# Reordering scores, value products, squares and evictions in a two-layer fp32 transformer kernel

**Profiler page.** One profiled execution on the slowest core, in us unless ns is written; L12 is line 12 of the kernel. 1 busy time (PEld: TensorE's weight loads), 2 busy tenths in 40 slices (PEclk: granted clock), 3 DMA queues, 4 the chain that ended last, 5 costly groups with the idle time before them and its releaser, 6 DMA issues. The chain is left out here.

```text
span 1286.8 us, 16082 instructions
## 1 busy us (share of the span) xinstructions
PE 1270.5 (99%) x5962; PEld 1012.8 (79%) x5962; DVE 854.2 (66%) x1481; ACT 591.4 (46%) x909; POOL 212.7 (17%) x169
## 2 busy tenths in 40 slices
PE   8999999999999999999999999999999999999997
PEld 7777678888888888888888887787778866668886
DVE  6666767898887388738873375788987356652253
ACT  6354776544443134313432365325784356654232
POOL 1323330000000000000000013440005411133551
PEclk9999999999999999999999999999999999999999
DMA  6111111222222222222222231322231210002511
GB/s 239 66 66 66 66 37 62 99 98 98 98 98 98 98 98 98 98 98 98 98 98 98 98 124 74 115 98 99 78 118 67 98 66 34 34 33 99 180 66 66
DMA packets 17483, 116.48 MB, mean 91 GB/s; under 512 B 1936, under 2 KB 2192, under 8 KB 4496
## 3 DMA queue, kind: packets, MB, share of 16 engines
q1 hardware_dynamic: 16272, 108.35, 23.7%
q10 hardware_dynamic: 1152, 7.34, 1.5%
HBM read 111.48 MB, written 4.19 MB: 90 GB/s over the span
## 5 line engine op out<-in xcount | busy, mean ns | idle before, releaser
L336 POOL TENSOR_TENSOR WL<-RAW,WH 128x512 fp32r<-128x512 f32 x156 | 209.4, 1374 | 1050.0 <-ACT WH L928 1050.0
L362 PE MATMUL PG<-XH,WH 128*128 128x512 f32 x928 | 365.6, 394 | 1.6 <-DVE WL L1435 1.6
L363 PE MATMUL PG<-XL,WH 128*128 128x512 f32 x928 | 361.3, 389 | 0.0
L364 PE MATMUL PG<-XH,WL 128*128 128x512 f32 x928 | 361.2, 389 | 0.0
L928 ACT ACTIVATE WH<-RAW 128x2048 fp32r<-128x2048 f32 x99 | 189.5, 1914 | 333.4 <-PE PG L364 213.3
L362 PEld LDWEIGHTS PG<-XH,WH 128*128 128x128 f32 x928 | 174.2, 188 | 43.7 <-issue 6.4
L364 PEld LDWEIGHTS PG<-XH,WL 128*128 128x128 f32 x928 | 174.2, 188 | 36.7
L363 PEld LDWEIGHTS PG<-XL,WH 128*128 128x128 f32 x928 | 174.3, 188 | 36.5 <-issue 1.2
L1392 DVE TENSOR_TENSOR WL<-RAW,WH 128x2048 fp32r<-128x2048 f32 x60 | 137.3, 2288 | 56.0 <-ACT WH L928 55.9
L1131 ACT ACTIVATE Z<-Z 128x512 f32<-128x512 f32 x32 | 20.3, 633 | 164.3 <-DVE Z L1724 164.3
L1708 DVE TENSOR_TENSOR U<-PG,R 128x1024 f32<-128x1024 f32 x32 | 39.1, 1223 | 50.0 <-PE PG L364 46.0
(11 more groups left out here) (325 smaller groups left out, 2100.8 us busy)
## 6 DMA issues: line engine op xcount, KB each, us to landing
RAW<-panels SPq DMA_DIRECT2D x99, 1024.0 KB, 4.8
x_spill<-XT ACTq DMA_DIRECT2D x1, 2048.0 KB, 6.5
XT<-x_spill ACTq DMA_DIRECT2D x1, 2048.0 KB, 7.9
out<-OT SPq DMA_DIRECT2D x8, 256.0 KB, 2.1
XT<-xT ACTq DMA_DIRECT2D x2, 512.0 KB, 5.7
RAW<-panels SPq DMA_DIRECT2D x2, 512.0 KB, 7.1
XT<-xT SPq DMA_DIRECT2D x2, 512.0 KB, 8.7
RGW<-rgw ACTq DMA_DIRECT2D x1, 512.0 KB, 3.5
```

The source lines that it names most:

```text
L336: ins = pool.tensor_tensor(WL[:, s].rearrange("p a b -> p (a b)")[:, piece], RAW[:, s, piece], WH[:, s].rearrange("p a b -> p (a b)")[:, p ...
L362: pe.matmul(o, WH[:, s, c, ms], xh[:, c, :], start=(c == 0), stop=False)
L363: pe.matmul(o, WH[:, s, c, ms], xl[:, c, :], start=False, stop=False)
L364: mm = pe.matmul(o, WL[:, s, c, ms], xh[:, c, :], start=False, stop=(c == DC - 1))
```

**Timings so far.**

| what | value |
|---|---|
| median of 3 runs | 1288.64 us (1288.61 to 1288.66) |
| the profiled execution: its own time / span | 1288.61 / 1286.8 us |
| granted TensorE clock, mean | 0.998 |
| TensorE busy | 1270.5 us (99%), 5962 matmuls |
| VectorE busy | 854.2 us (66%) |
| ScalarE busy | 591.4 us (46%) |
| GpSimd busy | 212.7 us (17%) |

**Computes.**

```python
def first_block(x, ...):
    h = rms_norm(x, attn_pre_g)
    q_a, k_a, v_a, q_b, k_b, v_b = split(h @ w_in)
    y_a = rms_norm(swa_sink_attention(q_a, k_a, v_a, sinks, slopes), swa_out_g)
    y_b = diff_attention(q_b, k_b, v_b, lam, slopes, subln_g, lambda_init)
    x = x + rms_norm(concat([y_a, y_b]) @ w_out, attn_post_g)
    return x + rms_norm(conv_ffn(rms_norm(x, ffn_pre_g), ...), ffn_post_g)

def second_block(x, ...):
    z = rms_norm_2(x, norm_g) @ w_in
    q, c_kv, q_idx, k_idx, w_idx, g_attn, x_rnn, g_rnn, merge = split_cols(z)
    s_idx = sum_j(relu(q_idx[j] @ k_idx.T) * w_idx[j])      # top 128 keys of each token
    y_attn = (sparse_mla_attention(q, c_kv, s_idx, w_uk, w_uv) * silu(g_attn)) @ w_attn_proj
    h = rg_lru(causal_depthwise_conv(x_rnn, conv_w, conv_b), w_a, b_a, w_x, b_x, lam)
    y_rnn = (h * silu(g_rnn)) @ w_rnn_proj
    g_a, g_r = split(sigmoid(merge + b_merge))
    return rms_norm_2(x + (g_a * y_attn + g_r * y_rnn) @ w_out, final_g)
```

**Modification.** The change has six parts. Both score products of a pair of attention units are issued at even steps w (they were issued at odd steps). The windowed value product moves from behind the fill and the transposes of its step to the place right behind the scores, ahead of the fill. The squares of the four windowed outputs are taken together at step 17, ahead of that step's copy, and added in two instructions (three before), and the sum of them on TensorE comes after the transposes of step 19. The sum for the first norm moves from behind the fifth to behind the fourth chunk of panel 1. The relu buffer of the indexer has two slots at another address, and four slots before. In the recurrent stage the convolution of the next group comes before, and the eviction of the merge panel with the low part after it comes behind, the low part of the recurrence output.

```diff
--- before.py
+++ after.py
@@ -152,7 +152,7 @@
 
 
         MD = at("MD", [P, 1152], 166)
-        RLU = at("RLU", [P, 4, S], 171)
+        RLU = at("RLU", [P, 2, S], 191)
         XC = at("XC", [P, 2, 2, S], 171)
         RGT = at("RGT", [P, 4, 2, S], 179)
         M2 = at("M2", [P, 8, S], 171)
@@ -480,7 +480,7 @@
             acc1 = once("n1_acc")
             pe.wait_ge(once("first_lo"), 1)
             one_panel(0, 0, ready=(once("x1_split"), 0), first=True)
-            one_panel(1, 1, inner=(0, 4, lambda: mean_square("n1", [(acc1, 1, SQ1[:, 0, :])])))
+            one_panel(1, 1, quarter_done=lambda: mean_square("n1", [(acc1, 1, SQ1[:, 0, :])]))
             one_panel(2, 0)
 
 
@@ -610,7 +610,7 @@
                 if k == 0:
                     pe.wait_ge(consts, 9)
                     pe.wait_ge(once("v_copied"), 5)
-                    pe.wait_ge(once("mix_acc"), 3)
+                    pe.wait_ge(once("mix_acc"), 1)
                 else:
                     pe.wait_ge(once("mix_r"), k)
                     pe.wait_ge(once("mix_sq"), k + 4)
@@ -637,9 +637,10 @@
             swa_scores(1)
             turn_values(0, 1)
             for w in range(32):
-                for v in (2,) if w == 0 else (w + 2, w + 3) if w % 2 == 1 else ():
-                    if v < 32:
-                        swa_scores(v) if v < 16 else diff_scores(v)
+                for v in (w + 2, w + 3) if w % 2 == 0 and w + 2 < 32 else ():
+                    swa_scores(v) if v < 16 else diff_scores(v)
+                if w < 20 and w % NB == 0 and w >= NB:
+                    swa_pv(w // NB - 1)
                 if w < 23:
                     fill_piece(2 * w + 2)
                     fill_piece(2 * w + 3)
@@ -648,11 +649,11 @@
                     low_piece(2 * (w - 23) + 1)
                 else:
                     high_chunk(4, (0, 1))
+                att_turn(w)
                 if w == 19:
                     mix_sums(0)
-                att_turn(w)
-                if w % NB == 0 and w >= NB:
-                    swa_pv(w // NB - 1) if w <= 16 else diff_pv(w // NB - 5)
+                if w % NB == 0 and w >= 20:
+                    diff_pv(w // NB - 5)
                 if w in (9, 10, 16, 17):
                     t = {9: 1, 10: 2, 16: 3, 17: 4}[w]
                     pe.wait_ge(evac, FIRST["fill1"][0] + (2 if t < 3 else 4))
@@ -1055,9 +1056,10 @@
                     ins = act.activation(dst(m, qb), PX[:, m, 0:(qb + 1) * P].rearrange("p (a b) -> p a b", b=P), ACT.Copy)
                 ins.then_inc(once(pre + "_copied"), 1)
 
-            def mix_square(c):
-                act.wait_ge(once("diff_out") if c >= 4 else once("swa_out"), c - 3 if c >= 4 else c + 1)
-                act.activation(MSQ[:, c, :], MIX[:, c, :], ACT.Square).then_inc(once("mix_sq"), 1)
+            def mix_square(k):
+                act.wait_ge(once("diff_out") if k else once("swa_out"), k if k else 4)
+                for c in range(4) if k == 0 else [3 + k]:
+                    act.activation(MSQ[:, c, :], MIX[:, c, :], ACT.Square).then_inc(once("mix_sq"), 1)
 
             def mix_hi(k, tiles=None):
                 for c in tiles or [3 + k]:
@@ -1079,21 +1081,19 @@
                     hi_ahead(FIRST["out1"][0])
                 if w == 31:
                     hi_ahead(FIRST["out1"][0] + 1)
-                if w in (6, 10, 14):
-                    mix_square((w - 6) // NB)
+                if w >= 17 and w % NB == 1:
+                    mix_square((w - 17) // NB)
                 if w == 31:
                     att_copy(w)
                 if w >= 18 and w % NB == 3:
                     factor("mix", MR[:], 3 if w < 31 else 1, (w - 19) // NB + 1)
                 if w < 31:
                     att_copy(w)
-                if w >= 17 and w % NB == 1:
-                    mix_square((w - 17) // NB + 3)
                 if w >= 25 and w % NB == 1:
                     mix_hi((w - 21) // NB)
                 if w in (9, 10, 16, 17):
                     copy_values({9: 1, 10: 2, 16: 3, 17: 4}[w], 1)
-            mix_square(7)
+            mix_square(4)
             mix_hi(3)
             factor("mix", MR[:], 1, 5)
             mix_hi(4)
@@ -1194,9 +1194,9 @@
                 for u in [4 * v + m for v in IDX_PLACES.get(k, {}).values() for m in range(4)]:
                     n = (u // 8 + 2) * P
                     act.wait_ge(once("idx_s"), u + 1)
-                    if u >= 4:
-                        act.wait_ge(once("idx_acc"), u - 3)
-                    act.activation(RLU[:, u % 4, 0:n], PX[:, u % 4, 0:n], ACT.Relu).then_inc(once("idx_relu"), 1)
+                    if u >= 2:
+                        act.wait_ge(once("idx_acc"), u - 1)
+                    act.activation(RLU[:, u % 2, 0:n], PX[:, u % 4, 0:n], ACT.Relu).then_inc(once("idx_relu"), 1)
                 hi_ahead(p0 + k)
                 if k == 4:
                     act.wait_ge(once("x3_split"), 8)
@@ -1574,12 +1574,6 @@
                     dve.tensor_tensor(XL[:, c, :], MIX[:, c, :], XH[:, c, :].bitcast(F32), ALU.subtract)\
                         .then_inc(once("mix_split"), 1)
 
-            def mix_add(c):
-                dve.wait_ge(once("mix_sq"), c + 1)
-                if c >= 2:
-                    dve.wait_ge(once("mix_acc"), c - 1)
-                dve.tensor_tensor(MSQ[:, 0, :], MSQ[:, 0, :], MSQ[:, c, :], ALU.add).then_inc(once("mix_acc"), 1)
-
             def diff_out(h):
                 dve.wait_ge(once("diff_pv"), h + 1)
                 dve.tensor_copy(MIX[:, 4 + h, :], PX[:, 3, :]).then_inc(once("diff_out"), 1)
@@ -1601,10 +1595,12 @@
                     att_logits(w + 2)
                 if w == 22:
                     mix_lo(0, range(4))
-                if w in (12, 16, 18):
-                    mix_add({12: 1, 16: 2, 18: 3}[w])
                 if w + 1 < 32:
                     att_probs(w + 1)
+                if w == 18:
+                    dve.wait_ge(once("mix_sq"), 4)
+                    link(dve.tensor_tensor(MSQ[:, 0:2, :], MSQ[:, 0:2, :], MSQ[:, 2:4, :], ALU.add))
+                    dve.tensor_tensor(MSQ[:, 0, :], MSQ[:, 0, :], MSQ[:, 1, :], ALU.add).then_inc(once("mix_acc"), 1)
                 if w % NB == 1 and w >= 5:
                     swa_out(w // NB - 1) if w <= 17 else diff_out(w // NB - 5)
                 if w == 20:
@@ -1809,7 +1805,7 @@
 
                     link(dve.tensor_scalar(acc, EC[:, (3 - qb) * P:], 1e29, -3e38, ALU.is_ge, ALU.mult))
                 dve.wait_ge(once("idx_relu"), u + 1)
-                dve.scalar_tensor_tensor(out=acc, in0=RLU[:, u % 4, 0:n], scalar=WX[:, 8 * qb + j:8 * qb + j + 1],
+                dve.scalar_tensor_tensor(out=acc, in0=RLU[:, u % 2, 0:n], scalar=WX[:, 8 * qb + j:8 * qb + j + 1],
                                          in1=acc, op0=ALU.mult, op1=ALU.add).then_inc(once("idx_acc"), 1)
                 dve.wait_ge(once("idx_acc"), u + 1)
 
@@ -1919,17 +1915,18 @@
             def mr_out(t):
                 dve.wait_ge(panel_done, p0 + 2 * t + 2)
                 dve.tensor_tensor(two(GA, t), psum_of(p0 + 1), rr(), ALU.mult).then_inc(evac, 1)
+                lo_ahead(p0 + 2 * t + 1)
 
             for t in range(4):
                 tt = slice(2 * t, 2 * t + 2)
                 xc = XC[:, t % 2]
                 if t >= 1:
                     rg_y(t - 1)
-                    mr_out(t - 1)
-                    rg_lo(t - 1)
-                    lo_ahead(p0 + 2 * t - 1)
                 if t < 3:
                     rg_conv(t + 1)
+                if t >= 1:
+                    rg_lo(t - 1)
+                    mr_out(t - 1)
                 dve.wait_ge(once("rg_conv"), 2 * t + 2)
                 dve.wait_ge(once("rg_ti"), t + 1)
                 dve.scalar_tensor_tensor(out=i_, in0=i_, scalar=1.0, in1=xc, op0=ALU.add, op1=ALU.mult)\
@@ -1956,7 +1953,6 @@
             rg_y(3)
             rg_lo(3)
             mr_out(3)
-            lo_ahead(p0 + 7)
             topk_round()
```

**Forecast.** TensorE, busy for 99% of the span, was taken to bound the kernel. The terms 2.9 + 0.7 + 0.6 + 1.7 = 5.9 us slower gave 1294.4 us, range 1290.5 to 1297.5, with slower at 0.83.

**Outcome.** Run time went up by 1.3%.

The changed kernel takes 1305.43 us (median of 4 runs, 1305.42 to 1305.87) against 1288.62 us before: ratio 1.0132, 95% interval 1.0113 to 1.0149. It is 16.8 us slower, where 5.8 us were forecast. The profiled execution took 1305.57 us, with a span of 1303.6 us and a mean granted TensorE clock of 0.997.

What follows compares the result with a forecast made beforehand.

Steps and rivals of the forecast that it cites:

- TensorE's stream is what counts: Whole kernel: TensorE is busy for 99% of the span, so only idle time put into or taken out of its stream counts.
- the merged squares and the late add: Attention stage: the merged squares lie off TensorE's path and the norm's late add leaves slack, 0 us.
- two relu slots: Indexer: the two relu buffers lie off TensorE's path, 0 us.
- moving the scores away: Attention stage: some eight fill bank turnovers covered only by transposes, 4.5 us, including present waits of 1.6; net 2.9 us.
- the second score product of step 0: Attention stage, step 0: it waits for logits ending at 48.85, where a fill could start at 48.20; 0.7 us.
- the price of one turnover: Attention stage, fill bank: about 0.4 us of TensorE idle time after four transposes and 0.6 after two.
- The norm's sum: Panel 1: moves three passes of 0.23 us ahead, and the weight load already waited 0.35; up to 0.6 us more.
- The recurrent part: Recurrent stage: convolution goes before the weight residual, which ends at 920.0; lag carried into the next group; 0.2 + 1.5 us.

**Why the prediction was wrong in size and right in direction.**

The main cause of the measured 16.8 us is that TensorE waits longer for results of VectorE and ScalarE, which were thought to have room where the change puts work: 11.3 us of it in the attention stage, mostly for the one PSUM bank that VectorE must empty before the next tile of the projection can fill it. The largest single part is the squares: taken out of the changed kernel, they gave 5.8 us back (1305.43 to 1299.62 us).

**That TensorE's stream is what counts: right.** It stayed busy for 98% of the span with the same 5962 matmuls. The start of a pass in the changed kernel less that of the same pass before, the lag, grows to the 16.8 us stretch by stretch, mostly at waits and in slower passes behind one.

**That the merged squares and the late add lie off TensorE's path, 0 us: wrong, the step that failed most.** The squares part alone, in the kernel before, cost 6.0 us. It was judged by whether the sum is needed late enough, and not by what queues behind it. On ScalarE four squares (2.19 us) stand ahead of the exponential of attention unit 19, which starts 1.7 us later than with the squares as before. VectorE waits 3.51 us for that exponential (1.08 us with the squares as before), then adds for 1.9 us, and only then empties the bank for which TensorE stands. The changed kernel waits 4.7 us there, against 1.0 us with the squares as before. With the two adds moved behind that eviction the wait was 2.8 us, so 1.9 us of the 3.7 are the adds; the other 1.8 us agree with the late exponential. The slow passes of the next paragraph (1.6 us) and a longer wait at the next emptying of the bank (0.5 us against 0.1) make up the rest of the 5.8 us. Whether four squares together would cost as much behind the copy, in place of ahead of it, was not run.

**The clock was left out.** Behind the wait of 4.7 us the granted clock was 0.51, the 1.2 GHz level, and eight passes were 0.43 us apart instead of 0.23: 1.6 us more. With the squares alone in the old kernel it was 0.50 for more than 5 us behind a wait of 3.96 us, and cost about 3 us in that execution. The Trainium skill ("TensorE: Matmul & The Clock Gate", section "Why this matters for your kernels") warns that idle gaps between bursts of matmuls put the clock back to half; this case's trace agrees, 0.51 against 1.00. In one execution with a wait of 2.81 us the passes behind it stayed 0.23 us apart.

**That two relu slots cost 0: wrong, 1.4 us.** With the indexer's relu buffer cut to two slots and nothing else changed, the kernel took 1290.01 us against 1288.58. ScalarE waited for VectorE's adds 13 times, 7.9 us in all; the relu also frees the bank of the scores, so TensorE waited three times for it, 1.2 us in all there and 1.3 us in the changed kernel.

**That moving the scores away leaves the emptying of the fill bank uncovered, 2.9 us, and delays the second score product of step 0 by 0.7 us: right as a mechanism, too small in size.** With the scores alone moved the kernel was 4.3 us slower; scores and value products together come to 5.6 us, against 3.6. The second score product did wait 0.63 us, but the next wait shrank from 0.77 to 0.56 us, and the lag grew by 0.3 us.

The mis-sized term is the price of one turnover, as the emptying of the fill bank between two of its tiles is called here. It was taken from the idle time alone, and the idle time itself was forecast well: TensorE waited 1.6 us for that bank in the kernel before and 4.8 us with scores and value products moved and the squares as before, 3.2 us more against the 2.9 forecast. But the lag grew by 4.9 us over the eight turnovers ahead of steps 3 to 17. Step 19 adds only 0.2 us to that.

Each turnover was taken as 0.4 us after four transposes, and the trace of the changed kernel shows that idle time, 0.44:

```profile
60.99 0.60 PE L589 MATMUL PX<-IDN,PD 128*128 128x128 f32 x4
62.02 0.47 PE L508 MATMUL PX<-XH,WH 128*128 128x512 f32 x1 [0.44 <-DVE PROJ L1549]
```

In the kernel before, the same pair without a wait:

```profile
55.92 0.60 PE L589 MATMUL PX<-IDN,PD 128*128 128x128 f32 x4
56.27 0.48 PE L508 MATMUL PX<-XH,WH 128*128 128x512 f32 x1
```

From start to start it is 1.03 us with the wait and 0.35 without, so this pair costs 0.68 us more and not 0.44. Idle time is counted from the modelled end of the last transpose, while a pass that needs no wait starts 0.25 us before that end. Over the eight turnovers the lag grew by 0.6 us each on average. Waits are not the whole of it: with the scores alone moved, three turnovers still covered by the value product had no wait and cost 0.4 us each. There the score pair, now behind four transposes, delays the next work on TensorE by more than it did behind the value product, for a reason that is not shown. Ten turnovers wait in the changed kernel, three did before. The Trainium skill ("Perfetto Trace Analysis", section "Matmuls") advises that independent matmul groups rotate through PSUM banks, so that emptying one overlaps the next group; here the fill pieces have one bank, and the waits for it agree with that.

**The norm's sum, up to 0.6 us: right.** The lag grows by 0.5 us there, with one wait of 0.6 us.

**The recurrent part, 1.7 us: mechanism right, half the size.** The convolution was forecast to make VectorE late with the low part of the weights. The new order alone, in the kernel before, cost 3.5 us. Of its four groups of tiles, 0 to 3, the forecast gave 0.2 us to group 1 and 1.5 us to group 2; in the changed kernel the lag grew by 0.5 in group 1, 1.6 in group 2, and twice by 0.2 besides. What was missed is where the lateness goes next. ScalarE rounds the first weight panel of the next stage only behind the square root of group 3. That is late, so GpSimd's low part starts late (at 974.10 us with the new order alone, at 970.34 before), and TensorE waits 0.9 us for it; the lag grows by 1.1 us at that panel.

In sum, 3.6 + 0.6 + 1.7 = 5.9 us were predicted (1294.4 us is 5.8 above the median of 1288.62), and those three terms measured 5.6 + 0.5 + 3.5 = 9.6 us. The two terms put at zero measured 5.8 + 1.4 = 7.2 us.

**What to carry to other kernels.**

An operation whose result is needed late is not free: in an engine with a fixed order its price is the delay of what stands behind it, here an exponential and an eviction. Before calling a moved operation off the path, follow the next instruction of the same engine to the first one that the bound engine waits for. And when a stretch of filler work shares one bank, look for what stands between its last pass and its next tile: moving the pairs of score products from there cost 4.3 us, though nothing was added. Take the price of such a place from start to start in both kernels, and not from the idle time shown: here the waits grew by 3.2 us and the time by 5.6 us.

**What the runs showed of the hardware.**

- Behind four transposes, a wait of a 128x512 pass cost about 0.25 us more than the idle time shown: start to start 1.03 us against 0.35, with 0.44 us idle in the record.
- A single wait of 4.7 us, in a kernel whose mean granted clock is 0.997, was followed by passes 0.43 us apart at a granted clock of 0.51. The slow stretch had eight passes there; with the squares alone in the kernel before it lasted more than 5 us at 0.50, and behind a wait of 2.81 us one profiled execution showed none.
